# Feed-forward entry of a two-block transformer kernel: VectorE makes the norm's diagonal matrices ahead of the third weight piece's remainder

**Profiler page.** The page is one execution under the profiler, slowest core; times in us unless marked ns, Lnnn a source line. Parts: engine busy times, 40 slices in busy tenths (PEclk is TensorE's granted clock), DMA queues, the critical chain, the costliest instruction groups (busy, mean ns, idle before and its releaser), DMA issues.

```text
span 1982.8 us, 28956 instructions
## 1 busy us (share of the span) xinstructions
PE 1830.4 (92%) x10170; PEld 1154.0 (58%) x10170; DVE 862.0 (43%) x1644; ACT 762.5 (38%) x1387; POOL 73.5 (4%) x97
## 2 busy tenths in 40 slices
PE   7899999998999999979999999998979999999996
PEld 6679998875799988854333333336964333333333
DVE  4776566568765566952111111114882111111113
ACT  5454334546543345523233233234532323323323
POOL 3300000110000000000000000000010000000000
PEclk9999999998999999989999999999989999999999
DMA  8545554460355545329999999997508999999994
GB/s 298 198 155 177 185 191 153 155 191 33 116 186 181 186 148 192 106 79 411 422 422 422 422 422 422 422 422 273 183 19 324 422 422 422 422 422 422 422 422 184
DMA packets 154037, 549.01 MB, mean 277 GB/s; under 512 B 10639, under 2 KB 70249, under 8 KB 105577
## 3 DMA queue, kind: packets, MB, share of 16 engines
q1 hardware_dynamic: 150368, 539.20, 70.3%
q0 software_dynamic: 3088, 8.10, 1.2%
q10 hardware_dynamic: 504, 0.66, 0.1%
HBM read 546.81 MB, written 1.11 MB: 276 GB/s over the span
## 4 chain that ended last, share of the span: by engine, by line
PE 50%; DMA 37%; DVE 6%; ACT 3%; issue 2%; POOL 1%; SPq 0%; ACTq 0%; DVEq 0%; POOLq 0%
DMA raw<-in_w_expert_down 36%; PE pb L1121 25%; PE pb L1665 6%; PE pb L1413 6%; PE pb L1635 2%; PE pb L1226 1%; PE pb L1249 1%; PE pb L1347 1%; PE pb L1602 1%; ACT parts L720 1%; PE pb L1272 1%; DVE parts L1788 1%; POOL rms L696 1%; PE pb L1711 1%; DMA raw<-in_w_in 1%
## 5 line engine op out<-in xcount | busy, mean ns | idle before, releaser
L1635 PE MATMUL pb<-raw,xw 128*64 128x512 f32 x2016 | 485.1, 604 | 6.5 <-ACT xw L995 5.3
L1788 DVE TENSOR_TENSOR parts<-raw,parts 128x2048 fp32r<-128x2048 f32 (+1 forms) x138 | 307.4, 2231 | 130.6 <-ACT parts L720 127.6
L720 ACT ACTIVATE parts<-raw 128x2048 fp32r<-128x2048 f32 (+1 forms) x138 | 256.7, 1866 | 225.5 <-PE pb L1121 163.3
L2371 DVE TENSOR_TENSOR qk<-qk,pb 128x256 f32<-128x256 f32 x126 | 52.8, 421 | 665.3 <-ACT qk L1005 665.3
L1121 PE MATMUL pb<-xT,parts 128*128 128x256 f32 (+1 forms) x2712 | 333.3, 283 | 0.0
L1121 PEld LDWEIGHTS pb<-xT,parts 128*128 128x128 f32 (+1 forms) x2712 | 329.2, 191 | 4.7 <-issue 2.9
L1665 PE MATMUL pb<-raw,qk 128*64 128x512 f32 x1008 | 242.4, 602 | 63.6 <-DMA raw<-in_w_expert_down 60.9
L1121 PE MATMUL pb<-parts,xT 128*128 128x512 f32 (+1 forms) x1200 | 272.2, 385 | 4.4 <-DVE xT L1799 3.9
L1635 PEld LDWEIGHTS pb<-raw,xw 128*64 128x64 f32 x2016 | 123.5, 136 | 232.2 <-issue 161.9
L1121 PEld LDWEIGHTS pb<-parts,xT 128*128 128x128 f32 x1200 | 218.0, 189 | 50.6 <-DVE xT L1799 4.7
L1665 PEld LDWEIGHTS pb<-raw,qk 128*64 128x64 f32 x1008 | 67.1, 136 | 236.7 <-issue 160.6
(11 more groups left out here) (303 smaller groups left out, 1360.8 us busy)
## 6 DMA issues: line engine op xcount, KB each, us to landing
raw<-in_w_expert_gate SPq DMA_DIRECT2D x126, 1024.0 KB, 12.6
raw<-in_w_expert_up SPq DMA_DIRECT2D x126, 1024.0 KB, 12.4
raw<-in_w_expert_down SPq DMA_DIRECT2D x126, 1024.0 KB, 12.7
raw<-in_w_ffn_gate SPq DMA_DIRECT2D x22, 1024.0 KB, 5.4
raw<-in_w_ffn_up SPq DMA_DIRECT2D x22, 1024.0 KB, 5.3
raw<-in_w_ffn_down SPq DMA_DIRECT2D x22, 1024.0 KB, 5.0
raw<-in_w_in SPq DMA_DIRECT2D x16, 1024.0 KB, 5.4
raw<-in_w_in_ab SPq DMA_DIRECT2D x12, 1024.0 KB, 12.1
```

The source lines that it names most:

```text
L720: nc.scalar.activation(parts[:, (SPL0[seg] + k) % SPL, 0, 0:kk * nn], raw[:, place, 0:kk * nn], ACT.Copy).then_inc(hi_done[seg], 1)
L1635: ins = mm(pb[m][rows, :], xw[:, 4 * hf + k, :], w[:, k, :], start=(hf == 0 and k < 2), stop=(hf == 1 and k >= 2))
L1788: v.tensor_tensor(two[:, 1, :], raw[:, place, 0:kk * nn], two[:, 0, :].bitcast(F32), ALU.subtract)\
L2371: v.tensor_tensor(d, d, pb[2 + m][:].rearrange("p (k i s) -> p k i s", k=4, i=2)[:, :, 1, :], ALU.add)\
```

**Old kernel.**

| | before |
|---|---|
| time, median of 3 runs | 1988.84 us |
| the profiled execution's own time | 1984.64 us |
| its span on the profile's page | 1982.8 us |
| TensorE matmuls busy | 1830.4 us (92%) |
| VectorE busy | 862.0 us (43%) |
| ScalarE busy | 762.5 us (38%) |
| GpSimd busy | 73.5 us (4%) |
| chain that ended last, by engine | PE 50%, DMA 37%, DVE 6%, ACT 3%, issue 2% |

**Computes.**

```python
def _rms(x, g):
    y = x * lax.rsqrt(jnp.mean(x * x, axis=-1, keepdims=True) + RMS_EPS)
    return y * g

def _swiglu(x, wg, wu, wd):                    # wg, wu: 1024 x 2816, wd: 2816 x 1024
    return (jax.nn.silu(x @ wg) * (x @ wu)) @ wd

def first_block(x, ...):
    h = x
    for i in range(2):
        xn = _rms(h, norm_mix[i])
        mix = _mixer_ab(xn, ...) if i % 2 == 0 else _mixer_nsa(xn, ...)
        h = h + mix
        h = h + _swiglu(_rms(h, norm_ffn[i]), w_ffn_gate[i], w_ffn_up[i], w_ffn_down[i])
        gate = jax.nn.sigmoid(_rms(h, norm_ple[i]) @ w_ple_gate[i])
        h = h + gate * (p[i] @ w_ple_proj[i])
    return h

def second_block(x, ...):                      # each layer: windowed attention and
    ...                                        # convolution, then a mixture of 32 experts
```

**Modification.** In `boundary`, the two norms that enter a feed-forward part call `rows` before the remainder of the third piece instead of after it. Nothing else in the program is touched; all instructions are the same, and only VectorE's order differs.

```diff
@@ def boundary(n, add) on VectorE
                     if c == 0:
                         split_to(seg, first + 1)
                     evac_half(n, c)
+                if n in (1, 4):
+                    rows(n)
                 split_to(seg, first + SPL)
@@ VectorE's program
             attention(0)
             for f in range(2):
                 out_residual(f)
-                rows(3 * f + 1)
                 ffn(f)
                 transpose_p(f)
                 ple(f)
```

**Estimate beforehand.** TensorE was taken to set the pace at both feed-forward entries, waiting there for VectorE's diagonals. Closing both waits gives 2.07 + 2.08 = 4.15 us off, for 1984.7 us, range 1982.9 to 1987.0 us.

**After the run.** Run time stayed within half a per cent, down by 0.28%.

| | before | after |
|---|---|---|
| time, median | 1988.61 us (19 runs, 1985.51 to 1991.55) | 1982.65 us (19 runs, 1979.61 to 1987.79) |
| ratio to before | | 0.9972, 95% interval 0.9965 to 0.9979 |
| the profiled execution's own time | 1984.64 us | 1984.94 us |
| its span | 1982.8 us | 1983.0 us |
| TensorE, VectorE, ScalarE, GpSimd busy | 1830.4, 862.0, 762.5, 73.5 us | 1833.8, 862.0, 762.4, 73.5 us |

The kernel became 0.28% faster (0.21 to 0.35%): 5.6 us of 1988.61 us, with an interval of 4.2 to 7.0 us. The forecast was 4.15 us faster, and the median lies 0.25 us under the low end of the range (1982.9 us).

What follows compares the result with a forecast made beforehand.

Steps and rivals of the forecast that it cites:

- the main cause: At both feed-forward entries TensorE waits 2.07 and 2.08 us for VectorE's diagonals; made first, both waits go, 4.15 us off.
- Nothing paid: Diagonals made first fit VectorE's idle time, about 150.3 to 150.8 us, before the remainder can start, so it isn't delayed.
- The other side, a late root: At the diagonals, root at 153.2 not 150.24 us: gate scaling 1.1 us later, two layers lose 1.1 us, 1990.0 us.
- What holds part of it back: VectorE's chain to the first hidden piece allows 1.62 + 0.54 = 2.16 us, just more than the 2.07 us wanted.
- Behind it TensorE only runs the same work earlier: After the two closed waits TensorE's work is the same, only earlier, so the gain is their sum, 4.15 us.
- The chances: For the whole kernel against a bound of 0.2% (3.98 us): 0.56 faster, 0.40 within, 0.04 slower.

**Why the prediction had the main cause right and missed a term.**

**The main cause.** At the entry of each of the two feed-forward parts TensorE stood idle, 2.07 us in the first layer and 2.08 us in the second, until VectorE had made two diagonal matrices behind the remainder of a weight piece. With the diagonals made first, both waits are gone from the trace, and TensorE keeps 2.05 + 2.10 = 4.15 us behind the first down products (the first matmuls that read the hidden piece, the product of gate and up part). The kernel measured 0.28% faster (0.21 to 0.35%), 5.6 us (4.2 to 7.0 us). With only the first layer changed it measured 2.6 us faster (0.8 to 4.4), with only the second 3.4 us (1.6 to 5.2).

**Nothing paid: right.** The prediction said that the diagonals fit into idle time of VectorE, which waited for ScalarE's rounding of the third piece. They did: they ended at 152.15 us, and VectorE still waited 0.25 us for the rounding. Against the rest of the execution, which came 1.39 us later, the remainder started 0.01 us later than before.

**The other side, a late root: it didn't happen.** The prediction's way to a loss was a root that GpSimd ends only at 153.2 us, with VectorE standing at it. The root ended at 151.64 us, which is 150.25 us with the 1.39 us taken off, and before it was 150.24 us. So GpSimd's two short instructions behind ScalarE's sums kept their time to 0.01 us.

**What holds part of it back: right in kind, a little off in size.** The prediction let TensorE gain 2.07 us and VectorE's chain to the hidden piece allow 2.16 us, so that the chain would just not matter. TensorE gained 2.23 us at the diagonals' matmuls, since in an unbroken row they start 0.16 us ahead of the modelled end of the matmuls before (152.90 us beside 147.07 + 5.99 = 153.06 us). That was more than the chain allowed, so the chain ended last: the hidden piece was done at 162.06 us, TensorE took it at 162.12 us, and in both layers the trace shows 0.2 us there in which TensorE waited for it. 2.05 and 2.10 us were kept. That the sum, 4.15 us, came out as forecast to the hundredth is luck: the two errors are small and of opposite sign.

That the chain counts, and not TensorE's hole alone, is shown by the run that filled the hole: with the second half of up 0 put ahead of the diagonals' matmuls and VectorE's order as before, no wait was left there, but TensorE waited 1.26 us for the gate scaling and 0.70 us for the hidden piece instead, and the time stayed (0.9998, interval 0.9987 to 1.0008; 0.16 us more in each layer at the place itself).

That those matmuls don't fill the hole by themselves is seen in the kernel before: the 24 of the second half of up 0 stood behind the diagonals' matmuls and none ran in the 2.07 us, though with the order of the two changed they ran in that very stretch. The Trainium skill says so too, in "PSUM — Partial Sum Buffer", section "Engine vs sequencer instructions": matmuls start and complete in program order. The trace agrees.

**"Behind it TensorE only runs the same work earlier": this step missed.** It left out, without a reason, that a hole can also lower TensorE's clock. When the kernel before was profiled once more, the granted clock behind the first layer's hole of 2.08 us fell to 0.92 and 0.66 in two stretches of 4 us, which is part of the time at the lower of its two levels, 1.2 instead of 2.4 GHz. The matmuls up to the first down product then took 10.70 us instead of 9.18 us, 1.52 us more. Behind holes of 3.34 us, made with one added sum ahead of the diagonals, it fell both times; behind holes of 5.85 us, with three sums, it fell both times as well, and the kernel was 12.5 us slower (9.9 to 15.1) where the added waits come to 7.6 us. After the change there is no hole at L1145, and from 144 to 172 us and from 540 to 568 us the granted clock was 1.00 throughout.

That the same hole lowers the clock in one execution and not in another agrees with the Trainium skill: "TensorE: Matmul & The Clock Gate", Part 1, says that the gate's window runs freely and does not start anew with a kernel. The trace agrees in so far as such a hole was followed by 1.00 in one execution and by 0.66 in another; the window itself is shown by no run here.

**What stays open.** The measured 5.6 us is 1.4 us more than the 4.15 us kept in the trace. The clock fell behind one of six holes of this length; at that rate it is worth 2 x 1.52 / 6 = 0.5 us an execution, an estimate from few holes. That gives about 4.65 us, within the measured 4.2 to 7.0 us. If the whole difference is to come from it, the clock would have to fall behind nearly every second hole.

The clock of whole executions says more. For each the mean granted clock is given, to 0.001. The 29 executions of the kernel before that ran beside the experiments took 1988.2 us in the mean, the 19 of the kernel after 1983.1 us, 5.1 us less. But those of the kernel before at 0.981, 0.982 and 0.983 took 1987.60, 1986.89 and 1985.58 us in the mean, and those of the kernel after 1984.07, 1982.33 and 1980.84 us. So at the same clock the gain is 3.5, 4.6 and 4.7 us, or 4.3 us by parallel straight lines through all executions of the two kernels (an estimate, with a standard error of 0.5 us). That is about the sum of the two waits, and the rest goes with the clock, which in the mean was 0.9810 before and 0.9816 after. Whether the closed holes raised it is not shown: the difference is less than twice its standard error (0.0003), and unchanged groups of matmuls alone took 0.5 to 1.4 us more in one execution than in another.

**The chances.** The forecast put the gain at 0.21%, just over the bound of 0.2%, and so gave 0.56 to faster by more than that. The median, 1982.65 us, lies under the low end of the range by 0.25 us; counted, as the forecast was, from 1988.84 us, the ratio of 0.9972 gives 1983.3 us, just inside it. The range was drawn around the sum of the waits alone; the term it lacked can only make the time of before longer, and so the gain larger.

**What to carry to other kernels.**

When an engine has idle time in front of a long instruction, a short one that another engine stands waiting for goes ahead of it, if its own input is there in time: here 0.5 us of work in each of two layers, moved by one place, was worth 4.15 us, and it cost nothing because the long instruction's input came later still. Before closing a wait, follow the chain from it to the next place where the same engine meets it, since only the smaller of the two bounds is kept; filling the hole with other work instead was worth nothing that could be measured. On TensorE a hole can be worth more than its length: in this kernel the granted clock fell behind each of the four holes of 3.34 and 5.85 us, and behind one of the six of about 2 us.

**What the runs showed of the hardware.**

Behind a hole of 2.07 to 2.08 us in otherwise dense matmuls the granted clock fell in one of six cases, and the matmuls up to the next fixed place took 1.52 us longer. Behind holes of 3.34 us it fell in two of two (1.48 and 2.53 us longer), and behind holes of 5.85 us in two of two (2.29 and 2.73 us longer). Around a wait of 2.73 to 2.75 us ahead of the first expert's 32 matmuls, which no change touched, it was lower in three of eight executions (8.49 to 8.79 us for 7.09 us).

The spread between executions of one kernel is as large as this change. The 19 of the kernel before lie between 1985.51 and 1991.55 us. From the third time that TensorE multiplies diagonals (L1145) to the end, over the same instructions, the profiled execution of before took 1982.8 - 778.84 = 1203.96 us and that of after 1983.0 - 776.05 = 1206.95 us; nearly all of that lies in three groups of matmuls at differing clocks. One profile each would have shown no gain (1982.8 and 1983.0 us); only place by place, and over 19 runs, is it seen.
